# Depthwise taps of a convolution stage: 2 lags x 64 channels instead of 4 lags x 32, shifted rows by ScalarE instead of by DMA

### Which function is being tuned?

```python
def conv_module(x, w_in, b_in, dw_w, dw_b, ln_g, ln_b, w_out, b_out):
    C = w_out.shape[0]                                   # 1024 channels
    h = x @ w_in + b_in
    h = h[..., :C] * jax.nn.sigmoid(h[..., C:])
    h = lax.conv_general_dilated(h, dw_w[:, None, :], window_strides=(1,),
                                 padding=[(CONV_WIDTH - 1, 0)],    # 31 taps, causal
                                 dimension_numbers=('NWC', 'WIO', 'NWC'),
                                 feature_group_count=C) + dw_b
    h = jax.nn.silu(layer_norm(h, ln_g, ln_b))
    return h @ w_out + b_out
```

### Which lines change?

A matmul of taps now contracts 2 lags x 64 channels: 16 steps of two column bands in place of 8 steps of four, as many matmuls as before. For each group of 64 channels the gated product is written straight into its unshifted rows of rep by VectorE, two instructions of 64 partitions a tile, and ScalarE copies those 64 rows with a shift of one token into the other half. conv_x and the 128 small DMAs of SyncE are gone. tap_w has four slots instead of eight whole tiles, is made by two instructions a tile, one tile ahead, and waits for its slot; all weights of the first three tiles are made before the first sums. Splits of weights are placed a little differently among the work of ScalarE and VectorE. The diff (the list of semaphores is left out: rep_ok stands in place of rep_zero and rep_in):

```diff
--- before.py
+++ after.py
@@ -64,11 +64,11 @@
 FFN = 2816
 FT = FFN // P
 CONV_W = 31
-SHIFTS = 4
-BAND = P // SHIFTS
-TAP_STEPS = -(-CONV_W // SHIFTS)
-REPS = 4
-REP_W = TM + SHIFTS * (TAP_STEPS - 1)
+LAGS = 2
+BAND = P // LAGS
+TAP_STEPS = -(-CONV_W // LAGS)
+TAP_SLOTS = 4
+REP_W = TM + CONV_W - 1
 
 SEG = 2 * P + HALO
 SEGS = KT * SEG
@@ -203,7 +203,7 @@
     cols = sb("cols", [P, N_COLS])[0]
     eps = sb("eps", [P, 1])[0]
     table = sb("table", [P, 1])[0]
-    tap_cols = sb("tap_cols", [P, KT, TAP_STEPS, SHIFTS])[0]
+    tap_cols = sb("tap_cols", [P, KT, LAGS, TAP_STEPS])[0]
     band = sb("band", [P, BAND])[0]
     res = sb("res", [P, KT, TX])[0]
     act_r, act_r_o, _ = sb("act_r", [P, KT, 2, TX], F32R)
@@ -291,12 +291,11 @@
     mean = over("mean", [P, TX])
     rstd = over("rstd", [P, TX])
 
-    tap_w = over("tap_w", [P, KT, TAP_STEPS * SHIFTS, BAND])
+    tap_w = over("tap_w", [P, TAP_SLOTS, LAGS, TAP_STEPS, BAND])
     assert region[0] <= nc.sbuf_usable_end
     region[0] = x_o
-    conv_x = over("conv_x", [P, KT, TX])
     conv_y = over("conv_y", [P, KT, TM])
-    rep = over("rep", [P, REPS, SHIFTS, REP_W])
+    rep = over("rep", [P, KT, LAGS, REP_W])
     ps = nc.alloc_psum_tensor("ps", [P, 8, HALF], F32)
 
     def sem(*names):
...
@@ -481,17 +479,6 @@
         sp.wait_ge(gv_full, 2)
         for u in range(G, len(UNITS)):
             bias_of(u)
-        for c in range(KT):
-            loads(chunks["conv_gate", 0].number + 2 * (c + 7))
-            if c == 0:
-                sp.wait_ge(rep_zero, 1)
-            if c >= REPS:
-                sp.wait_ge(taps_full, c - REPS + 1)
-            sp.wait_ge(glu_ok, c + 1)
-            for lag in range(SHIFTS):
-                for g in range(SHIFTS):
-                    dst, src = rep_parts(c, lag, g)
-                    sp.dma_start(dst, src).then_inc(rep_in[c % REPS], 16)
         loads(len(ordered))
         for k in range(KT):
             sp.wait_ge(ln_y, 4 * KT + k + 1)
@@ -834,14 +821,14 @@
 
                 def taps(c):
 
-                    pe.wait_ge(tap_w_ok, c + 1)
-                    pe.wait_ge(rep_in[c % REPS], 16 * SHIFTS * SHIFTS * (c // REPS + 1))
+                    pe.wait_ge(tap_w_ok, LAGS * (c + 1))
+                    pe.wait_ge(rep_ok, LAGS * (c + 1))
                     bank(TAP_BANK[c % 2], (conv_ok, c + 1))
                     for j in range(TAP_STEPS):
-                        at = SHIFTS * (TAP_STEPS - 1 - j)
-                        for g in range(SHIFTS):
-                            last = nc.tensor.matmul(taps_sum(c)[g * BAND:(g + 1) * BAND], tap_w[:, c, j * SHIFTS + g, :],
-                                                    rep[:, c % REPS, g, at:at + TM], start=(j == 0), stop=(j == TAP_STEPS - 1))
+                        at = LAGS * (TAP_STEPS - 1 - j)
+                        for g in range(LAGS):
+                            last = nc.tensor.matmul(taps_sum(c)[g * BAND:(g + 1) * BAND], tap_w[:, c % TAP_SLOTS, g, j, :],
+                                                    rep[:, c, g, at:at + TM], start=(j == 0), stop=(j == TAP_STEPS - 1))
                     last.then_inc(taps_full, 1)
                 for c in range(KT):
                     if c + 3 < KT:
@@ -868,12 +855,10 @@
     def taps_sum(c):
         return ps[:, TAP_BANK[c % 2], 0:TM]
 
-    def rep_parts(c, lag, g):
-
-        first = max(0, lag + 2 - SHIFTS)
-        n0 = first + SHIFTS - 2 - lag
-        return (rep[lag * BAND:(lag + 1) * BAND, c % REPS, g, first:],
-                conv_x[g * BAND:(g + 1) * BAND, c, n0:n0 + REP_W - first])
+    def lag_rows(g, lag):
+
+        half_ = (g + lag) % LAGS
+        return slice(half_ * BAND, (half_ + 1) * BAND)
 
     def h_parts(f, t):
         return h_r[:, 2 * f * t:2 * (f + 2) * t].rearrange("p (f x t) -> p f x t", f=2, x=2)
@@ -1194,9 +1179,10 @@
                     lo_copy(("conv_value", c))
                     if c == 4:
                         norm_shifted(2)
+                    upto(conv_ahead(c, 3) - 1, act)
                     act.wait_ge(sum_done, STEP["conv_gate", c] + 1)
                     if c >= 2:
-                        act.wait_ge(glu_ok, c - 1)
+                        act.wait_ge(glu_ok, LAGS * (c - 1))
                     nc.scalar.activation(silu_f[:, c % 2, :], sum_f[:, (2 * c) % 4, :], ACT.Sigmoid,
                                          bias=col("conv_b_in", KT + c)).then_inc(sig_ok, 1)
 
@@ -1204,6 +1190,9 @@
                     act.wait_ge(sig_ok, 2 * c + 1)
                     nc.scalar.mul(x, x, col("halo_ok")).then_inc(sig_ok, 1)
                     upto(conv_ahead(c, 3), act)
+                    for g in range(LAGS):
+                        act.wait_ge(glu_ok, LAGS * c + g + 1)
+                        nc.scalar.copy(rep[lag_rows(g, 1), c, g, 1:REP_W], rep[lag_rows(g, 0), c, g, 0:REP_W - 1]).then_inc(rep_ok, 1)
                     if c >= 4:
                         norm_square(2, c - 4)
                 for k in range(KT - 4, KT):
@@ -1280,15 +1269,13 @@
 
         dve.wait_ge(late_in, 16)
         dve.wait_ge(const_ok, 1)
-        nc.vector.memset(tap_cols[(SHIFTS - 1) * BAND:, :, TAP_STEPS - 1, :], 0.0).then_inc(tap_cols_ok, 1)
-        for lag in range(SHIFTS):
-            rows = slice(lag * BAND, (lag + 1) * BAND)
-            nc.vector.tensor_copy(band[rows, :], ident[rows, rows]).then_inc(band_ok, 1)
-            steps_ = len(range(lag, CONV_W, SHIFTS))
-            for g in range(SHIFTS):
-                src = cols[g * BAND:(g + 1) * BAND, COLS["taps"][0]:COLS["taps"][0] + KT * CONV_W]
-                nc.vector.tensor_copy(tap_cols[rows, :, 0:steps_, g],
-                                      src.rearrange("p (c j) -> p c j", j=CONV_W)[:, :, lag::SHIFTS]).then_inc(tap_cols_ok, 1)
+        for g in range(LAGS):
+            nc.vector.tensor_copy(band[lag_rows(g, 0), :], ident[lag_rows(g, 0), lag_rows(g, 0)]).then_inc(band_ok, 1)
+            nc.vector.memset(tap_cols[lag_rows(g, 1), :, g, TAP_STEPS - 1:], 0.0).then_inc(tap_cols_ok, 1)
+            src = cols[lag_rows(g, 0), COLS["taps"][0]:COLS["taps"][0] + KT * CONV_W].rearrange("p (c j) -> p c j", j=CONV_W)
+            for lag in range(LAGS):
+                steps_ = len(range(lag, CONV_W, LAGS))
+                nc.vector.tensor_copy(tap_cols[lag_rows(g, lag), :, g, 0:steps_], src[:, :, lag::LAGS]).then_inc(tap_cols_ok, 1)
         for ty in range(2):
             dve.wait_ge(cmp_b, ty + 1)
             a_half = ps[0:DH, CMP_BANK[ty], 0:132].rearrange("p (h n) -> p h n", h=2)
@@ -1518,14 +1505,16 @@
                     square_sum(e, m - 2)
             norm(e)
 
-        def tap_weights(c):
-
-            if c == 0:
-                dve.wait_ge(tap_cols_ok, SHIFTS * SHIFTS + 1)
-                dve.wait_ge(band_ok, SHIFTS)
-            shape = [P, TAP_STEPS * SHIFTS, BAND]
-            taps = tap_cols[:, c].rearrange("p j g -> p (j g)").unsqueeze(2).broadcast_to(shape)
-            nc.vector.tensor_tensor(tap_w[:, c], taps, band[:].unsqueeze(1).broadcast_to(shape), ALU.mult).then_inc(tap_w_ok, 1)
+        def tap_weights(c, g):
+
+            if c == g == 0:
+                dve.wait_ge(tap_cols_ok, 2 * LAGS + 2)
+                dve.wait_ge(band_ok, LAGS)
+            if c >= TAP_SLOTS:
+                dve.wait_ge(taps_full, c - TAP_SLOTS + 1)
+            shape = [P, TAP_STEPS, BAND]
+            nc.vector.tensor_tensor(tap_w[:, c % TAP_SLOTS, g], tap_cols[:, c, g].unsqueeze(2).broadcast_to(shape),
+                                    band[:].unsqueeze(1).broadcast_to(shape), ALU.mult).then_inc(tap_w_ok, 1)
 
         def convolved(c):
 
@@ -1548,24 +1537,26 @@
                 def glu(c):
                     dve.wait_ge(sum_done, STEP["conv_value", c] + 1)
                     dve.wait_ge(sig_ok, 2 * c + 2)
-                    nc.vector.scalar_tensor_tensor(out=conv_x[:, c, :], in0=sum_f[:, (2 * c + 1) % 4, :],
-                                                   scalar=col("conv_b_in", c), in1=silu_f[:, c % 2, :],
-                                                   op0=ALU.add, op1=ALU.mult).then_inc(glu_ok, 1)
-                nc.vector.memset(rep[:, :, :, 0:1], 0.0).then_inc(rep_zero, 1)
+                    for g in range(LAGS):
+                        rows = lag_rows(g, 0)
+                        nc.vector.scalar_tensor_tensor(out=rep[rows, c, g, :], in0=sum_f[rows, (2 * c + 1) % 4, 0:REP_W],
+                                                       scalar=col("conv_b_in", c)[rows], in1=silu_f[rows, c % 2, 0:REP_W],
+                                                       op0=ALU.add, op1=ALU.mult).then_inc(glu_ok, 1)
+                for g in range(LAGS):
+                    nc.vector.memset(rep[lag_rows(g, 1), :, g, 0:1], 0.0)
                 for c in range(3):
-                    tap_weights(c)
-                for c in range(3):
+                    for g in range(LAGS):
+                        tap_weights(c, g)
+                for c in range(KT):
                     sums(c)
```

(19 more changed lines are left out.)

### What does the profiler show before the change?

How to read it: one execution, slowest core, us unless ns; L and a number is a source line. 1 busy time by engine, 2 the same in 40 slices (tenths; PEclk the granted TensorE clock), 3 DMA queues, 4 the chain that set the end, 5 groups by cost and what they waited for, 6 DMA issues and landing times.

```text
span 626.7 us, 12146 instructions; the slowest of 8 cores (619.7 to 626.7 us)
## 1 busy us (share of the span) xinstructions
PE 525.2 (84%) x4671; PEld 457.5 (73%) x4674; DVE 431.7 (69%) x794; ACT 365.2 (58%) x677; POOL 76.9 (12%) x124
## 2 busy tenths in 40 slices
PE   5999999798989969999899885475258799997894
PEld 4567997665757969999899784464248688887794
DVE  3653615577875788999869897522006779999696
ACT  4343325678666677887766664422107488878673
POOL 4100001410000011332200000000001012323000
PEclk8899999988979999999989987877659889999898
DMA  8952463991220767999949813343250529999651
GB/s 238 287 164 68 136 135 101 173 223 45 67 69 1 209 230 227 313 310 314 314 153 310 279 39 96 96 160 97 96 171 20 176 87 298 329 336 317 239 203 33
DMA packets 45989, 112.21 MB, mean 179 GB/s; under 512 B 5715, under 2 KB 20947, under 8 KB 45763
## 3 DMA queue, kind: packets, MB, share of 16 engines
q1 hardware_dynamic: 45184, 108.97, 55.9%
q0 software_dynamic: 640, 2.09, 1.3%
q10 hardware_dynamic: 108, 0.38, 0.2%
HBM read 108.26 MB, written 0.60 MB: 174 GB/s over the span
## 4 chain that ended last, share of the span: by engine, by line
PE 41%; DVE 29%; issue 18%; ACT 8%; DMA 3%; SPq 0%; POOL 0%; ACTq 0%; DVEq 0%
DVE w_lo L400 13%; PE ps L642 10%; PE ps L550 5%; PE ps L843 5%; PE ps L649 4%; PE ps L576 4%; ACT w_hi L391 3%; PE ps L756 3%; DVE h_f L1603 2%; PE ps L742 2%; PE ps L558 2%; DVE late_lo L400 2%; DVE sum_f L1592 2%; PE ps L582 2%; DMA w_raw<-in_x_t 1%
## 5 line engine op out<-in xcount | busy, mean ns | idle before, releaser
L400 DVE TENSOR_TENSOR w_lo<-w_raw,w_hi 128x1024 bf16<-128x1024 f32 x81 | 98.5, 1233 | 20.5 <-ACT w_hi L391 19.9
L391 ACT CAST w_hi<-w_raw 128x1024 fp32r<-128x1024 f32 (+1 forms) x85 | 86.3, 1034 | 19.3 <-PE ps L649 10.9
L400 DVE TENSOR_TENSOR w_lo<-late_raw,w_hi 128x1024 bf16<-128x1024 f32 x75 | 93.4, 1254 | 3.8 <-ACT w_hi L391 3.4
L642 PE MATMUL ps<-act_r,w_hi 128*128 128x320 f32 (+1 forms) x480 | 87.0, 322 | 4.4 <-DVE sum_f L1310 2.0
L391 ACT CAST w_hi<-late_raw 128x1024 fp32r<-128x1024 f32 x75 | 77.1, 1039 | 3.7 <-PE ps L649 3.7
L642 PEld LDWEIGHTS ps<-act_r,w_hi 128*128 128x128 f32 (+1 forms) x480 | 72.6, 191 | 6.0 <-DVE sum_f L1310 2.2
L843 PE MATMUL ps<-rep,tap_w 128*32 128x128 f32 x512 | 28.4, 413 | 46.8 <-issue 46.8
L843 PEld LDWEIGHTS ps<-rep,tap_w 128*32 128x32 f32 x512 | 25.5, 171 | 48.3 <-issue 48.3
L642 PE MATMUL ps<-act_r_m,w_hi 128*128 128x256 f32 x352 | 53.7, 294 | 1.6 <-DVE act_r_m L1472 1.5
L642 PE MATMUL ps<-h_r,w_hi 128*128 128x320 f32 (+1 forms) x304 | 48.3, 311 | 6.1 <-ACT w_hi L391 5.6
L642 PEld LDWEIGHTS ps<-h_r,w_hi 128*128 128x128 f32 x304 | 43.9, 200 | 7.1 <-ACT w_hi L391 6.5
(11 more groups left out here) (244 smaller groups left out, 1018.9 us busy)
## 6 DMA issues: line engine op xcount, KB each, us to landing
w_raw<-in_weights SPq DMA_DIRECT2D x94, 512.0 KB, 5.5
late_raw<-in_weights SPq DMA_DIRECT2D x88, 512.0 KB, 5.7
w_raw<-in_x_t SPq DMA_DIRECT2D x8, 512.0 KB, 5.8
nbias<-bias_scratch SPq DMA_DIRECT2D x6, 512.0 KB, 11.5
rep<-conv_x SPq DMA_DIRECT2D x96, 19.5 KB, 2.2
w<-in_w SPq DMA_DIRECT2D x1, 1024.0 KB, 9.7
nbias_late<-bias_scratch SPq DMA_DIRECT2D x2, 512.0 KB, 16.0
nbias<-bias_scratch SPq DMA_DIRECT2D x8, 112.0 KB, 10.9
```

What stands on the lines that cost most here:

```text
L391: nc.scalar.copy(out, raw).then_inc(hi_done, 1)
L400: e.tensor_tensor(lo_part(c, 0, c.cols), raw, hi_part(c, 0, c.cols), ALU.subtract).then_inc(c.lo[0], 1)
L642: nc.tensor.matmul(ps[0:m, b, 0:2 * t], hi_part(c, o_, o_ + m), x(k)[0], start=(k == 0), stop=False)
```

### What were the times without the change?

| | us |
|---|---|
| median of 3 runs | 628.25 |
| lowest, highest | 627.96, 628.49 |
| the profiled execution | 628.46 |
| span of its slowest core | 626.7 |
| TensorE busy, share of the span | 525.2 (84%) |
| VectorE busy | 431.7 (69%) |
| ScalarE busy | 365.2 (58%) |
| L843 in the chain that ended last | 5% of the span |

### Faster or slower?

The kernel now needs 6.1% less time.

The kernel after takes 590.33 us against 628.37 us, a ratio of 0.9393 (95% interval 0.9374 to 0.9411): 38 us less. The profiled execution took 590.65 us, its slowest core (core 3; of before it was core 2) has a span of 588.9 us. Of the four executions of the kernel after one took 620.34 us with the clock of four cores at 0.85 to 0.89; ratios, intervals and single times of the experiments leave such slow executions out.

A forecast was written before the change was run, and what follows sets the result against it. SyncE's issues set the convolution beat (11.7 us). Without them, first taps near 378.5, seven beats of 7.5 (52.5) and last taps of 4 to 7 end near 437 against 469.96: 33 us less, 595 us, range 585 to 607.

The forecast's parts named there:

- The main cause: Convolution stage: SyncE's issue of 128 small transfers sets the beat, 16 x 0.59 = 9.5 us per channel tile; all go.
- TensorE's price of the taps: Convolution taps on TensorE: sixteen steps of two bands take 6.8 us at the low clock, about 3.8 at the full one.
- The strongest way to the other side: TensorE taps: two 64-channel bands don't overlap; group 13.6 us, beats 14 to 17, time about 660 us; slower given 0.03.
- The first tap group: Start of the convolution stage: first taps near 378.5 us instead of 384.3, though tile 0's sums come 3.6 us later.
- seven beats of 7.5 us: Convolution stage, between the starts of the eight tap groups: seven beats of 7.5 us, 52.5 us together.
- 6 us for the last group: End of the convolution stage: the last taps were put at 4 to 7 us.
- VectorE's 6.9 to 7.3 us a tile: Convolution stage: VectorE's work per tile sums to 6.9 us, taken as 7.3 with its waits on ScalarE.
- a fall of the clock in the gaps: TensorE holds the full clock for the first five tiles; in the last three it may idle and its clock fall.
- the 437 us: End of the convolution stage's last tap group: forecast near 437 us against 469.96 before, 33 us less.

### Why the prediction held, and which step missed

The prediction gave 595 us (585 to 607) and 33 us of gain; 590.33 us and 38 us were measured.

**The main cause, as it was named: one engine issued too many small transfers.** Before, SyncE issued 16 transfers of 20 KB for each tile of 128 channels, 0.59 us each, and a tap group (the matmuls of one tile's taps) couldn't start before the last had landed. With just these transfers put back into the changed kernel it took 634.99 us, against 630.79 for the kernel before beside it; with half of them given to GpSimd in the kernel before, nothing else changed, the time was 0.9394 of before, and the change itself makes 0.9393. The second run excludes bytes, number of transfers and landing time; the first excludes that the new geometry brought the gain by itself. TensorE's clock was lower before (0.71 in the stage against 0.92), but the price of the groups didn't set the beat: in every tile the tap group started 1.3 us after SyncE's sixteenth issue had ended, as soon as the last transfer had landed. The size was named a little low: 9.5 us a tile from 16 x 0.59, where the queue of the kernel before shows 10.0 to 10.8 us, as 0.04 us lie between two issues and some issue takes up to 1.4 us. With 1.1 us for the loads of weights between them that is the whole beat of 11.7 us.

This is the exception to a rule of thumb: the Trainium skill, page "DMA: Bandwidth & Descriptors", section "Issuing engines are not separate DMA queues", says that DMAs from different engines share the same 16 DMA engines, and that starting them from several saves only the sequencer's time to initiate them, "which is usually small relative to the DMA itself". The trace agrees with the first half (the transfers landed no sooner from two issuers, in 3.5 us in the median instead of 2.2). With small transfers in a row the second half turns, in this kernel: landings of 1.8 to 2.2 us overlap, issues of 0.59 us add up, 16 of them a tile.

**TensorE's price of the taps.** The change makes 16 steps of two column bands out of 8 steps of four. The prediction took the sixteen at 3.8 us at the full clock and 6.8 at the low one, from the step of four bands (0.42 us) and a matmul of the mean (0.24). Measured: 3.65 and 6.62 us. The strongest way to the other side, that two bands would not overlap as four did, didn't occur: 0.228 us a step with two, 0.236 with four, against 0.24 for one matmul of the mean. The Trainium skill, page "TensorEngine Tiling (Array Packing)", section "Theoretical Speedup", gives up to 2x for a small dimension up to 64 and up to 4x up to 32. The runs agree: the same number of matmuls takes 3.65 us in two bands and 1.89 us in four, a factor of 1.93.

**The first tap group** was put at 378.5 us and came at 379.5, in place of 384.3: three more tap-weight instructions stand ahead of it (the first sums start 3.1 us later), but no 16 transfers lie between its gated product and it.

**The step that missed: seven beats of 7.5 us.** The prediction added up seven equal distances between the starts of eight tap groups, and 6 us for the last group. They sum to 48.6 us instead of 52.5, but they are not alike: 12.6, 8.6, 7.6, 7.6, and three of 4.07 us. The first came out 5 us longer than forecast: TensorE's order has, ahead of the second tap group, the matmul that needs conv_y of the first tile, which VectorE makes only after the sums, splits, tap weights and products of three more tiles; it worked 13.73 of the 14 us from 380 to 394, and TensorE 9.66. The second came out 1.1 us longer, as the tap group behind that pause took 4.90 us instead of 3.65. The prediction took the beat of the steady state from the start. The last three came out 3.4 us shorter each: tap group and share of the mean alone, 3.65 + 0.42. The prediction feared VectorE's 6.9 to 7.3 us a tile there, and a fall of the clock in the gaps. But VectorE's own beat, read in the run of the changed kernel with half of the tap steps left out, is 6.3 us against TensorE's 7.6 (the sum of the mean durations, 6.9 us, counts overlaps twice: two tap-weight instructions of 1.217 us take 2.27 together); it had run ahead by then and worked only 1.39 us of the last ten, and with TensorE never idle the clock stood at 1.00, so that the last group took 3.65 us and not 6. Together: 1.0 us for the later first group, 6.4 for the first four beats, less 10.3 for the last three and 2.4 for the last group, is 5.3 us earlier than the 437 us at which the prediction had the last group end; 431.66 us were measured, and that is the 5 us between forecast and time. So the total came nearer than its terms: the beats of the start were too short in it by 6 us, those of the end too long by 13.

**What the gain is net of.** Two bands instead of four cost TensorE 3.65 - 1.89 = 1.76 us a tile, 14 us in all, and VectorE 8 more tap-weight instructions of 1.22 us. The kernel before without any small transfer, its taps multiplying zeros, took 574.97 us, 56 us less than the kernel before beside it. So 56 us hung on the transfers, and the change takes 38 of them. That the other 18 are the geometry's price is not shown: it fits the run of the changed kernel with half of the tap steps (580.96 us), but a kernel with four bands whose shifted rows cost as little as those of two wasn't built.

What stays open: why single issues of SyncE take up to 1.4 us where most take 0.59. In the kernel before with half of its transfers left out, too, the beat of the last tiles (6.3 and 7.75 us) is SyncE's: its eight issues and two loads took 6.5 us, and the last eight issues alone 6.33.

### What carries over to other kernels?

Count the DMA starts of one engine within the beat of a pipeline, times the issue that the trace shows (0.59 us here, with 0.04 to the next), and compare the sum with the beat: an engine that doesn't compute can be the limit while the DMA engines are a third busy and TensorE works about half of the time. The cheapest remedy to try first is another issuer, which here gained as much as a new geometry, though its own last tiles still waited for SyncE; the pauses that the chain calls "issue" ahead of TensorE are the sign to look for. And where a stage has tiles with and without extra work, sum them apart: an engine that is second by a small margin in the full tiles has run ahead by the time the light ones come; and look at how the pipeline fills, where a matmul that stands early in TensorE's order but needs late work of VectorE cost 5 us here.

### What did the runs show of the hardware?

- A small transfer costs SyncE 591 ns of issue in the median and GpSimd 496 ns; sixteen in a row from SyncE took 10.0 to 11.4 us, with 0.04 us between two and some issue of up to 1.4 us.
- Float32 matmuls of 128 rows and 128 columns of data into 2 or 4 column bands overlap almost fully: 0.228 and 0.236 us for a step of all bands at the full clock, 0.40 to 0.46 after a pause, with a granted clock of 0.50 to 0.62 in the window around it.
- A VectorE instruction on 64 partitions took as long as on 128 (380 and 381 ns for 158 and 160 elements in a row), so one split by partitions costs twice.
